# Mamba-2 chunks: the C-B scores are copied to SBUF in bf16 by ScalarE, and VectorE multiplies the decays by the copy

## The chip, the cores and the metric

The kernel runs on all 8 cores of one Trainium2 chip, each core on its own batch entry (2048 prompt rows) and 16 of the 128 samples. The metric is the device time in microseconds of the slowest core. Engines: PE is TensorE, ACT is ScalarE, DVE is VectorE, POOL is GpSimd, SP is SyncE.

## What is computed

Two layers of a hybrid recurrent model. The change lies in layer 0, in the Mamba-2 branch, which goes through the sequence in chunks of 128 rows. Cut to that:

```python
cb = einsum('bctgn,bcsgn->bctsg', cc, bc)             # C-B scores of a chunk, one 128x128 matrix a group g
wts = cb[..., None] * exp(seg) * dtc[:, :, None]      # seg: differences of the summed decays, -inf above the diagonal
y_diag = einsum('bctsgh,bcsghp->bctghp', wts, xc)     # 8 heads h a group, 64 columns p a head
st = einsum('bcsgn,bcsgh,bcsghp->bcghpn', bc, exp(a_last - acs) * dtc, xc)
s = exp(a_last) * s + st                              # the state, from chunk to chunk
y_off = einsum('bctgn,cbghpn,bctgh->bctghp', cc, s_start, exp(acs))
y = (y_diag + y_off + D * x) * silu(z); y = y * rsqrt(mean(y * y) + eps) * norm_w
```

## The kernel before, in words

A core works through its 2048 rows in two passes (`ps` 0 and 1) of 1024 rows. In each pass stage a makes the projections and the recurrent branch, stage b the Mamba-2 chunks with the output projections laid between them, then come a seam, layer 1 and another seam. All activations are kept in SBUF; the weights stream through a ring of eight slots.

Stage b has 16 units m in a pass, one for each of 8 chunks (`j`) and 2 groups of heads (`g`). Each engine has an order of its own for the steps of all units, written down as a table of due times (`CHUNK_B`, `Z_B`, `OUT_B`, `ONCE_B`) that `b_order` sorts; the engines meet only through semaphores, and each runs its own list strictly in order. The steps of one unit:

- PE `seg`: the differences of the summed decays of 8 heads, 128x1024, into a pair of PSUM banks; ACT `seg` takes their exponential into the bf16 tile `Ee[g]` (line 1601).
- PE `xt`: five transposes (x in four blocks, and B) and the C-B scores `pb[:, 320:448]` into one bank of their own (group X, line 1021 and 1022). There is a single such bank, so the transposes of the next unit wait until this one is declared empty. ACT `xt` copies the x part to `xtm[g]` (line 1594) and the B part to `btm[g]` (line 1595).
- DVE `xd`: two multiplications by step size and decay, `xdt` and `xdt2` (lines 2122 and 2125). DVE `w`: `Ee` times the scores, the same 128x128 matrix for all 8 heads (line 2113). DVE `s2`: the state's update (lines 2131 and 2137), which needs PE's `S` (line 1054).
- PE `yd` (lines 1063 and 1064) and `yo` (line 1070); DVE `y1` and `yz` (lines 2143, 2151 and 2156) scale, add and multiply by the SiLU of z; ACT `sq` (lines 1618 to 1622) makes the norm's factor; DVE `yn` (line 2162) applies it; PE `yt` (line 1077) transposes; ACT `yt` (line 1634) copies the result to `mixT`.
- ACT `sb` (line 1613) casts the state for the next unit's `yo`. For every second unit PE and ACT also make z (lines 1044 and 1608). The output projection lies between: its first half on PE at line 957, its second at line 1097, added to `hT` by DVE at lines 2029 and 2046.

PE's `S` and `yt` share bank 7. In the steady part DVE's round is y1, yn of the unit before, yz, s2 of the next unit, then xd and w of the one after that; ACT's is sq, z, yt, seg, xt, sb.

Semaphore values: `signal.up(ps, m, k)` names an increment, `signal.at(ps, m, k)` is the wait for it. `bank.empty(engine, ...)` ties the bank's release to the latest increment of that engine. In stage b, tiles are laid out by a running address, up to `xbc_at`, where `xbcT` begins.

Of the kernel before, what the change touches and what calls it, by code (L numbers as in the profile page):

```python
# [6 lines left out]
F32, BF16 = mybir.dt.float32, mybir.dt.bfloat16  # L7
AF = mybir.ActivationFunctionType
ALU = mybir.AluOpType
# [413 lines left out]
def write_program(counts):  # L423
# [5 lines left out]
    with ExitStack() as es:  # L429
        pe, act, dve = Engine(nc.tensor), Engine(nc.scalar), Engine(nc.vector)  # L430
# [54 lines left out]
        scratch = keep.at  # L485
# [13 lines left out]
        r = Region(mix_at)  # L499
        ss2 = r.take("ss2", [16, 3 * 1536])  # L500
        ss3 = r.take("ss3", [16, 1024])
        r = Region(scratch + 12480)
        xin = [r.take(f"xin{i}", [128, 4, 1024]) for i in range(2)]
        wnf = r.take("wnf", [128, 1024])
        r = Region(scratch + 12480)
        f2r = [r.take(f"f2r{i}", [16, w]) for i, w in enumerate((1024, 1024, 1536, 1024, 1024, 1536))]
        so = r.take("so", [128, 8, 128])
        r = Region(scratch + 12480 + 32768)
        xsn = r.take("xsn", [16, 1024])
        r = Region(scratch)  # L510
# [10 lines left out]
        for i in range(2):  # L521
            bx.append(r.take(f"bx{i}", [128, 3 + TH], BF16))
            bcs.append(r.take(f"bcs{i}", [128, NS]))
            dgB.append(r.take(f"dgB{i}", [128, 4, 128], BF16))
        xbc_at = scratch + 50240
        r = Region(xbc_at)
        xbcT = r.take("xbcT", [128, 12, TH], BF16)
        assert r.at <= limit
        r = Region(scratch)
# [4 lines left out]
        never = r.take("never", [128, 128], BF16)  # L534
        dtaB = r.take("dtaB", [128, NCH, 16], BF16)
        dtaN = r.take("dtaN", [128, NCH, 16], BF16)
        Sb, Ee, xtm, btm, xdt, xdt2, ytmp, yy, ynb, ssq = ([] for _ in range(10))
        for i in range(2):
            Sb.append(r.take(f"Sb{i}", [128, 512], BF16))
            Ee.append(r.take(f"Ee{i}", [128, 8, 128], BF16))  # L540
            xtm.append(r.take(f"xtm{i}", [128, 512], BF16))
            btm.append(r.take(f"btm{i}", [128, 128], BF16))
            xdt.append(r.take(f"xdt{i}", [128, 512], BF16))
            xdt2.append(r.take(f"xdt2{i}", [128, 512], BF16))
            ytmp.append(r.take(f"ytmp{i}", [128, 512]))
            yy.append(r.take(f"yy{i}", [128, 512]))
            ynb.append(r.take(f"ynb{i}", [128, 512], BF16))
            ssq.append(r.take(f"ssq{i}", [128, 2]))
# [3 lines left out]
        r = Region(scratch)  # L552
        pin_c = r.take("pin_c", [128, 8, 256])
        r = Region(scratch + 8320)
        pTl_c = r.take("pTl_c", [128, 2, NCOL], BF16)
        pin, pTl = (pin_b, pin_c), (pTl_b, pTl_c)
        r = Region(scratch)
# [29 lines left out]
        r = Region(samples_at)  # L587
# [8 lines left out]
        r = Region(samples_at)  # L596
        s_E = r.take("s_E", [16, 1024])
        s_bct = r.take("s_bct", [16, 512])
        r = Region(samples_at + 10240)
# [5 lines left out]
        r = Region(samples_at)  # L605
        vst = [r.take(f"vst{i}", [128, 128]) for i in range(2)]
        r = Region(scratch)
        ss1 = r.take("ss1", [16, 3 * 1024])
        r = Region(samples_at)
        yo = [r.take(f"yo{i}", [128, 1024]) for i in range(3)]  # L610
        assert r.at <= kept
        r = Region(seam_at)
# [8 lines left out]
        r = Region(square_at)  # L621
# [749 lines left out]
        def scalar_program():  # L1371
            A = nc.scalar
# [183 lines left out]
            def branch_b(ps):  # L1556
                for st, m in b_order(ps, "act"):
                    if st == "sf":
                        act.wait_ge(*p_smp.at("ss"))
                        pb = bank.of("s_ss")  # L1560
                        A.activation(out=s_rs[:], in_=pb[:, 0:32], func=AF.Ln, scale=1.0 / 512.0, bias=EPS).then_inc(*a_smp.up("ln"))
                        bank.empty(act, "s_ss")
                        act.wait_ge(*a_smp.at("ln"))
                        A.activation(out=s_rs[:], in_=s_rs[:], func=AF.Exp, scale=-0.5).then_inc(*a_smp.up("rs"))
                        continue
                    if st == "dec":
                        act.wait_ge(*p_dec.at(ps))
                        pb = bank.of("dec", ps)
                        A.activation(out=eall[:].rearrange("p a j h -> p (a j h)"), in_=pb[:, 0:384], func=AF.Exp).then_inc(*a_dec.up(ps))
                        bank.empty(act, "dec", ps)  # L1570
                        continue
                    if st == "hq":
                        h_bf16(ps, 0, 0, m)
                        continue
                    if st == "pt":
                        p_block(ps, 0, m)
                        continue
                    if st == "zs":
                        act.wait_ge(*p_z.at("s", m))
                        pb = bank.of("zs", m)  # L1580
                        A.activation(out=szT[:, 4 * m:4 * m + 4, :], in_=pb[:, 0:64].rearrange("p (i b) -> p i b", b=16), func=AF.Silu).then_inc(*a_z.up("s", m))
                        bank.empty(act, "zs", m)
                        continue
                    j, g = divmod(m, 2)
                    if st == "xt":
                        act.wait_ge(*p_xt.at(ps, m))
                        if m > 1:
                            act.wait_ge(*p_yd.at(ps, m - 2))
                            act.wait_ge(*p_S.at(ps, m - 2))
                        if j == 0:  # L1590
                            A.copy(out=Sb[g][:], in_=Sssm[:, 512 * g:512 * (g + 1)]).then_inc(*a_Sb.up(ps, m))
                        pb = bank.of("xt", ps, m)
                        pv = pb.bitcast(BF16)
                        A.copy(out=xtm[g][:], in_=pv[:, 0:512]).then_inc(*a_xt.up(ps, m, 0))
                        A.copy(out=btm[g][:], in_=pv[:, 512:640]).then_inc(*a_xt.up(ps, m, 1))
                    elif st == "seg":
                        act.wait_ge(*p_seg.at(ps, m))
                        if m > 1:
                            act.wait_ge(*p_yd.at(ps, m - 2))
                        pb = bank.of("seg", ps, m)  # L1600
                        A.activation(out=Ee[g][:].rearrange("p h t -> p (h t)"), in_=pb, func=AF.Exp).then_inc(*a_seg.up(ps, m))  # L1601
                        bank.empty(act, "seg", ps, m)
                    elif st == "z":
                        act.wait_ge(*p_z.at(ps, m))
                        if m > 0:
                            act.wait_ge(*d_yz.at(ps, m - 1))
                        pb = bank.of("z", ps, m)
                        A.activation(out=sz[:].rearrange("p a f -> p (a f)"), in_=pb, func=AF.Silu).then_inc(*a_z.up(ps, m))
                        bank.empty(act, "z", ps, m)
                    elif st == "sb" and j < NCH - 1:  # L1610
                        act.wait_ge(*d_S.at(ps, m))
                        act.wait_ge(*p_yo.at(ps, m))
                        A.copy(out=Sb[g][:], in_=Sssm[:, 512 * g:512 * (g + 1)]).then_inc(*a_Sb.up(ps, m + 2))
                    elif st == "sq":
                        act.wait_ge(*d_yz.at(ps, m))
                        if m > 1:
                            act.wait_ge(*d_yn.at(ps, m - 2))
                        A.activation(out=ytmp[g][:], in_=yy[g][:], func=AF.Square, accum_out=ssq[g][:, 0:1]).then_inc(*a_sqz.up(ps, m))
                        act.wait_ge(*a_sqz.at(ps, m))
                        A.activation(out=ssq[g][:, 1:2], in_=ssq[g][:, 0:1], func=AF.Ln, scale=1.0 / 512.0, bias=EPS).then_inc(*a_rz.up(ps, m, 0))  # L1620
                        act.wait_ge(*a_rz.at(ps, m, 0))
                        A.activation(out=ssq[g][:, 1:2], in_=ssq[g][:, 1:2], func=AF.Exp, scale=-0.5).then_inc(*a_rz.up(ps, m))
                    elif st == "yt":
                        act.wait_ge(*p_yt.at(ps, m))
                        pb = bank.of("yt", ps, m)
                        if (ps, m) == (1, 0):
                            act.wait_ge(*d_smp.at("y", 31))
                            for k in range(2):
                                act.wait_ge(*sS_out[k].at(30 + k))
                        if m == 1:  # L1630
                            act.wait_ge(*p_out.at("ab_out", ps, 0, 7))
                            if ps == 0:
                                act.wait_ge(*p_out.at("ab_outs", 0, 7))
                        A.copy(out=mixT[:, b_slot(4 * g):b_slot(4 * g) + 4, j * 128:(j + 1) * 128], in_=pb.bitcast(BF16)[:, 0:512].rearrange("p (c t) -> p c t", t=128)).then_inc(
                            *a_yt.up(ps, m))
                        bank.empty(act, "yt", ps, m)
# [202 lines left out]
        def vector_program():  # L1839
# [241 lines left out]
            def branch_b(ps):  # L2081
                for st, m in b_order(ps, "dve"):
# [24 lines left out]
                    hs = slice(8 * g, 8 * g + 8)  # L2107
                    Sg = Sssm[:, 512 * g:512 * (g + 1)]
                    if st == "w":
                        dve.wait_ge(*a_xt.at(ps, m, 1))  # L2110
                        dve.wait_ge(*a_seg.at(ps, m))
                        pb = bank.of("xt", ps, m)
                        V.tensor_tensor(out=Ee[g][:], in0=Ee[g][:], in1=pb[:, 320:448].unsqueeze(1).to_broadcast([128, 8, 128]), op=ALU.mult).then_inc(*d_W.up(ps, m))
                        bank.empty(dve, "xt", ps, m)
                    elif st == "xd":
                        dve.wait_ge(*a_xt.at(ps, m, 0))
                        dve.wait_ge(*a_dec.at(ps))
# [582 lines left out]
```

## Time and profile before

| | |
|---|---|
| median of 3 runs | 1790.9 us |
| lowest and highest | 1789.2 and 1802.82 us |
| the profiled execution, span of the slowest core | 1792.5 us |
| spans of all cores in it | 1768.3 to 1792.5 us |
| busy, share of the span | PE 85%, DVE 70%, ACT 65%, POOL 17% |

The profile is of one execution, on core 0, which was the slowest; its page gives the span and no separate time for it. Busy shares are averages over stages with different limits. All rows below are of core 0. A duration is that of an instruction; two instructions of one engine may overlap by a little, so what one costs its engine is better read as the distance from its start to the next one's.

### The profile page before, as it was taken

How to read it: one execution, taken by the hardware profiler on the slowest of the kernel's cores; microseconds unless marked ns; L12 is line 12 of the kernel's file. 1: busy time of each engine (PE TensorE's matmuls, PEld its weight loads, DVE VectorE, ACT ScalarE, POOL GpSimd, SP SyncE). 2: the span in 40 equal slices, each digit the busy share in tenths (PEclk: the TensorE clock that was granted, in tenths of full speed). 3: DMA queues.
4: the chain of work that ended last, by engine and by line, in shares of the span. 5: the costliest groups of instructions: out<-in, count | busy, mean ns of one | idle time of the engine just before them, and what ended most of it. 6: DMA issues, size and time to landing. Idle time of an engine off the chain costs nothing.

```text
span 1792.5 us, 32144 instructions; the slowest of 8 cores (1768.3 to 1792.5 us)
## 1 busy us (share of the span) xinstructions
PE 1529.4 (85%) x10788; PEld 859.6 (48%) x10970; DVE 1262.9 (70%) x1912; ACT 1166.7 (65%) x1776; POOL 311.3 (17%) x265
## 2 busy tenths in 40 slices
PE   5999797799899998789699888879888889888598
PEld 4444354444555555435344344544545555545345
DVE  4566578836888768836688858856677886777656
ACT  3788647826788667826388737756588875578433
POOL 1000000002342243200366600001111111111100
PEclk8999999989999999989799989989999999999699
DMA  9233730256484565655535461034867676757413
GB/s 192 34 38 43 121 48 1 35 85 81 67 118 66 91 84 87 117 139 104 129 78 112 99 119 24 1 68 56 131 115 131 117 143 122 112 125 152 114 28 110
DMA packets 230869, 162.97 MB, mean 91 GB/s; under 512 B 8547, under 2 KB 222863, under 8 KB 230646
## 3 DMA queue, kind: packets, MB, share of 16 engines
q0 software_dynamic: 114448, 80.26, 34.3%
q1 hardware_dynamic: 116262, 80.66, 16.5%
q8 instruction: 92, 1.51, 0.4%
q14 instruction: 67, 0.55, 0.1%
HBM read 205.65 MB, written 35.82 MB: 135 GB/s over the span
## 4 chain that ended last, share of the span: by engine, by line
PE 54%; DVE 18%; issue 11%; ACT 8%; DMA 7%; POOL 1%; SPq 1%; DVEq 1%; ACTq 0%; POOLq 0%; another core or an unknown queue 0%
PE pb L787 17%; PE pb L1097 7%; PE pb L957 6%; PE pb L1140 5%; PE pb L1261 4%; DMA wb<-ab_w_out 2%; DVE c_U L2335 2%; PE pb L776 2%; PE pb L1044 2%; DVE c_B L2273 2%; DVE hs_lm L2295 1%; DVE xnT L1888 1%; DVE c_At L2314 1%; ACT hs_S L1782 1%; DMA y_p<-yo 1%
## 5 line engine op out<-in xcount | busy, mean ns | idle before, releaser
L787 PE MATMUL pb<-xnT,wb 128*128 128x512 bf16 x2360 | 546.3, 384 | 26.9 <-DVE xnT L1888 6.7
L787 PEld LDWEIGHTS pb<-xnT,wb 128*128 128x128 bf16 x2432 | 235.0, 99 | 301.2 <-issue 41.2
L1097 PE MATMUL pb<-mixT,wb 128*128 128x512 bf16 x498 | 120.8, 401 | 13.4 <-DVE mixT L2367 8.1
L957 PE MATMUL pb<-mixT,wb 128*128 128x512 bf16 x497 | 115.2, 388 | 16.3 <-DMA wb<-ab_w_out 13.4
L1261 PE MATMUL pb<-wb,xnT 128*128 128x256 bf16 x1024 | 123.1, 281 | 1.6 <-ACT rstd L1430 1.6
L1140 PE MATMUL pb<-xnT,wb 128*128 128x512 bf16 x498 | 118.7, 379 | 2.4 <-DVE hT L2046 1.6
L1261 PEld LDWEIGHTS pb<-wb,xnT 128*128 128x128 bf16 x1024 | 102.6, 101 | 20.0 <-issue 2.0
L2415 POOL DMA_DIRECT2D wb<-c_w_in x64 | 57.3, 900 | 270.7 <-PE pb L776 142.8
L2335 DVE SCALAR_TENSOR_TENSOR c_U<-c_U,c_sce,pb 128x128 f32<-128x128 f32 x224 | 77.7, 347 | 24.0 <-DVE c_U L2335 0.9
L2046 DVE TENSOR_TENSOR hT<-hT,pb 128x1024 f32<-128x1024 f32 x32 | 39.0, 1219 | 72.4 <-PE pb L1097 70.2
L1097 PEld LDWEIGHTS pb<-mixT,wb 128*128 128x128 bf16 x512 | 51.8, 102 | 78.5 <-issue 26.7
L957 PEld LDWEIGHTS pb<-mixT,wb 128*128 128x128 bf16 x512 | 50.2, 99 | 74.8 <-issue 20.4
L1640 ACT CAST xnT<-hT 128x1024 bf16<-128x1024 f32 x32 | 33.4, 1047 | 72.7 <-DVE hT L2046 72.7
L2273 DVE TENSOR_TENSOR_SCAN c_B<-onesF,c_g 128x1024 f32<-128x1024 f32 x32 | 74.1, 2316 | 7.8 <-ACT c_g L1732 7.8
L2463 POOL TENSOR_TENSOR hs_S<-hs_S,hs_eg 128x1024 f32<-128x1024 f32 x16 | 31.5, 1967 | 267.5 <-ACT hs_eg L1754 232.0
L1140 PEld LDWEIGHTS pb<-xnT,wb 128*128 128x128 bf16 x512 | 49.7, 98 | 58.1 <-issue 2.0
L2029 DVE TENSOR_TENSOR hT<-hT,pb 128x1024 f32<-128x1024 f32 x32 | 39.0, 1219 | 52.4 <-PE pb L957 52.4
L1601 ACT ACTIVATE Ee<-pb 128x1024 bf16<-128x1024 f32 x32 | 32.8, 1024 | 60.4 <-PE pb L1034 60.0
L1803 ACT ACTIVATE c_osq<-pb 128x512 bf16<-128x512 f32 x64 | 34.9, 594 | 56.0 <-PE pb L1312 56.0
L2322 DVE TENSOR_TENSOR hs_S<-hs_S,pb 128x1024 f32<-128x1024 f32 x32 | 39.0, 1221 | 43.4 <-ACT hs_S L1782 26.9
L2177 DVE TENSOR_TENSOR plesg<-plesg,pb 128x512 f32<-128x512 f32 x64 | 43.7, 683 | 36.4 <-ACT plesg L1670 31.9
L1670 ACT ACTIVATE plesg<-pb 128x512 f32<-128x512 f32 x64 | 37.6, 593 | 42.9 <-PE pb L1140 30.8
(349 smaller groups left out, 3473.0 us busy)
## 6 DMA issues: line engine op xcount, KB each, us to landing
wb<-c_w_in POOLq DMA_DIRECT2D x64, 512.0 KB, 10.0
wb<-ab_w_in POOLq DMA_DIRECT2D x18, 1024.0 KB, 13.3
hs_S<-sc SPq DMA_DIRECT2D x32, 512.0 KB, 5.5
cs<-hs_S SPq DMA_DIRECT2D x32, 512.0 KB, 3.8
xin<-xp SPq DMA_DIRECT2D x4, 2048.0 KB, 14.5
wb<-ab_w_out POOLq DMA_DIRECT2D x8, 1024.0 KB, 14.4
wb<-ple_gate POOLq DMA_DIRECT2D x8, 1024.0 KB, 9.3
wb<-c_w_out POOLq DMA_DIRECT2D x8, 1024.0 KB, 11.8
```

The source lines that it names most:

```text
L787: i = T.matmul(pb[:, 512 * u:512 * u + 512], lhsT=wt[:, kc, fcol:fcol + 128], rhs=xnT[:, kc, 512 * u:512 * u + 512], start=kc == 0, stop=k ...
L957: i = T.matmul(pb[:, t0:t0 + 512], lhsT=w[:, k, (c % 4) * 128:(c % 4) * 128 + 128], rhs=mixT[:, slots[k], t0:t0 + 512], start=k == 0, stop ...
L1097: i = T.matmul(pb[:, 512 * c:512 * c + 512], lhsT=w[:, k, f0:f0 + 128], rhs=mixT[:, slot(k), 512 * u:512 * u + 512], start=k == 0, stop=k ...
L1140: i = T.matmul(pb, lhsT=weight(key)[:, kc, (c % 4) * 128:(c % 4 + 1) * 128], rhs=xnT[:, kc, 512 * u:512 * u + 512], start=kc == 0, stop=kc ...
L1261: i = T.matmul(pb[:, j * 256:(j + 1) * 256], lhsT=xnT[:, kc, t0:t0 + 128], rhs=wv[:, kc, :], start=kc == 0, stop=kc == 7)
L2029: V.tensor_tensor(out=hT[:, c, 0:TH], in0=hT[:, c, 0:TH], in1=pb, op=ALU.add).then_inc(*d_out.up(name, ps, half, c))
L2046: V.tensor_tensor(out=h2, in0=h2, in1=pb.rearrange("p (c t) -> p c t", t=512), op=ALU.add).then_inc(*d_out.up(name, ps, 1, c2, u))
L2177: V.tensor_tensor(out=plesg[c % 2][:], in0=plesg[c % 2][:], in1=pb, op=ALU.mult).then_inc(*d_ple.up(ps, layer, u, c, 0))
L2273: V.tensor_tensor_scan(out=c_B[s][:], data0=onesF[:, 0:1].to_broadcast([128, TH]), data1=c_g[s][:, 0:TH], initial=0.0, op0=ALU.mult, op1=A ...
L2322: V.tensor_tensor(out=hs_S[:, 8 * u:8 * u + 8, :], in0=hs_S[:, 8 * u:8 * u + 8, :], in1=pb.rearrange("p (b v) -> p b v", v=128), op=ALU.ad ...
L2335: V.scalar_tensor_tensor(out=c_U[:, j, :], in0=c_U[:, j - 1, :] if j else Sc[:, h, :], scalar=c_sce[s][:, j:j + 1], in1=pb[:, j * 128:(j + ...
L2415: G.dma_start(out=weight(key), in_=src).then_inc(*w_in[PLACES[done][0]].up(key))
```

## The change

After its two copies out of the bank, ACT makes a third one, of the scores, into a new bf16 tile `cbm[g]` in SBUF, and the bank is declared empty by it. DVE's `w` waits for this third copy in place of the second, reads `cbm[g]` in place of the bank, and no longer declares the bank empty. `xbcT` begins 320 bytes further on, to make room. The engines' tables of due times are the same.

```diff
--- before.py
+++ after.py
@@ -522,7 +522,7 @@
             bx.append(r.take(f"bx{i}", [128, 3 + TH], BF16))
             bcs.append(r.take(f"bcs{i}", [128, NS]))
             dgB.append(r.take(f"dgB{i}", [128, 4, 128], BF16))
-        xbc_at = scratch + 50240
+        xbc_at = scratch + 50560
         r = Region(xbc_at)
         xbcT = r.take("xbcT", [128, 12, TH], BF16)
         assert r.at <= limit
@@ -534,12 +534,13 @@
         never = r.take("never", [128, 128], BF16)
         dtaB = r.take("dtaB", [128, NCH, 16], BF16)
         dtaN = r.take("dtaN", [128, NCH, 16], BF16)
-        Sb, Ee, xtm, btm, xdt, xdt2, ytmp, yy, ynb, ssq = ([] for _ in range(10))
+        Sb, Ee, xtm, btm, cbm, xdt, xdt2, ytmp, yy, ynb, ssq = ([] for _ in range(11))
         for i in range(2):
             Sb.append(r.take(f"Sb{i}", [128, 512], BF16))
             Ee.append(r.take(f"Ee{i}", [128, 8, 128], BF16))
             xtm.append(r.take(f"xtm{i}", [128, 512], BF16))
             btm.append(r.take(f"btm{i}", [128, 128], BF16))
+            cbm.append(r.take(f"cbm{i}", [128, 128], BF16))
             xdt.append(r.take(f"xdt{i}", [128, 512], BF16))
             xdt2.append(r.take(f"xdt2{i}", [128, 512], BF16))
             ytmp.append(r.take(f"ytmp{i}", [128, 512]))
@@ -1593,6 +1594,8 @@
                         pv = pb.bitcast(BF16)
                         A.copy(out=xtm[g][:], in_=pv[:, 0:512]).then_inc(*a_xt.up(ps, m, 0))
                         A.copy(out=btm[g][:], in_=pv[:, 512:640]).then_inc(*a_xt.up(ps, m, 1))
+                        A.copy(out=cbm[g][:], in_=pb[:, 320:448]).then_inc(*a_xt.up(ps, m, 2))
+                        bank.empty(act, "xt", ps, m)
                     elif st == "seg":
                         act.wait_ge(*p_seg.at(ps, m))
                         if m > 1:
@@ -2107,11 +2110,9 @@
                     hs = slice(8 * g, 8 * g + 8)
                     Sg = Sssm[:, 512 * g:512 * (g + 1)]
                     if st == "w":
-                        dve.wait_ge(*a_xt.at(ps, m, 1))
+                        dve.wait_ge(*a_xt.at(ps, m, 2))
                         dve.wait_ge(*a_seg.at(ps, m))
-                        pb = bank.of("xt", ps, m)
-                        V.tensor_tensor(out=Ee[g][:], in0=Ee[g][:], in1=pb[:, 320:448].unsqueeze(1).to_broadcast([128, 8, 128]), op=ALU.mult).then_inc(*d_W.up(ps, m))
-                        bank.empty(dve, "xt", ps, m)
+                        V.tensor_tensor(out=Ee[g][:], in0=Ee[g][:], in1=cbm[g][:].unsqueeze(1).to_broadcast([128, 8, 128]), op=ALU.mult).then_inc(*d_W.up(ps, m))
                     elif st == "xd":
                         dve.wait_ge(*a_xt.at(ps, m, 0))
                         dve.wait_ge(*a_dec.at(ps))
```

## Rows read from the trace of the kernel before

**Rows 1.** The page's first line, and the shares of the chain that ended last

```profile
span 1792.5 us, 32144 instructions; the slowest of 8 cores (1768.3 to 1792.5 us)
...
PE 54%; DVE 18%; issue 11%; ACT 8%; DMA 7%; POOL 1%; SPq 1%; DVEq 1%; ACTq 0%; POOLq 0%; another core or an unknown queue 0%
```

**Rows 2.** Stretches, first pass: length; PE, PEld, DVE, ACT, POOL busy (count); clock; DMA

```profile
258.00:272.00 14.00, 11.03 (x147) 7.21 (x147) 11.96 (x18) 9.24 (x20) 0.88 (x1) 1.00 0.50 78
272.00:286.00 14.00, 10.38 (x78) 6.00 (x76) 12.79 (x19) 10.80 (x21) 0.00 (x0) 0.76 0.00 1
286.00:307.00 21.00, 14.52 (x157) 8.89 (x158) 18.40 (x27) 17.84 (x31) 0.00 (x0) 1.00 0.00 1
307.00:342.00 35.00, 32.45 (x255) 18.45 (x261) 31.06 (x43) 26.37 (x50) 0.00 (x0) 1.00 0.01 2
342.00:360.00 18.00, 9.87 (x105) 6.42 (x103) 14.71 (x21) 13.17 (x26) 1.57 (x2) 0.81 0.56 88
```

**Rows 3.** The same view, two stretches of the second pass

```profile
1115.00:1135.00 20.00, 14.19 (x137) 8.82 (x138) 18.34 (x27) 16.89 (x30) 0.00 (x0) 0.91 0.00 1
1135.00:1171.00 36.00, 33.59 (x257) 19.04 (x261) 30.73 (x43) 26.51 (x50) 0.00 (x0) 0.96 0.00 1
```

**Rows 4.** DVE's timeline: start, duration, line, operation, tiles (us)

```profile
266.12 1.21 DVE L2113 TENSOR_TENSOR Ee<-Ee,pb 128x1024 bf16<-128x1024 bf16 x1
267.25 0.68 DVE L2143 TENSOR_TENSOR ytmp<-pb,eall 128x512 f32<-128x512 f32 x1
...
272.98 1.21 DVE L2113 TENSOR_TENSOR Ee<-Ee,pb 128x1024 bf16<-128x1024 bf16 x1
```

**Rows 5.** Pieces of the chain, both passes: start, length, what

```profile
266.12 1.21 DVE Ee L2113
...
348.84 0.80 DVE Ee L2113
...
1092.59 1.21 DVE Ee L2113
...
1106.33 0.17 ACT btm L1595
1106.50 0.51 ACT Sb L1613
...
1178.13 0.45 DVE Ee L2113
```

**Rows 6.** Line 2113 alone, two stretches: length, DVE busy (count); clock; DMA

```profile
258.00:360.00 102.00, 14.55 (x12) 0.93 0.17 27
1086.00:1190.00 104.00, 14.57 (x12) 0.91 0.17 27
```

**Rows 7.** Groups on DVE by shape, whole span: busy us, mean ns | idle before

```profile
L2301 DVE SCALAR_TENSOR_TENSOR c_q<-c_q,c_B 128x1024 bf16<-128x1024 bf16 x32 | 39.4, 1233 | 3.0 <-ACT c_B L1762 2.9
L2113 DVE TENSOR_TENSOR Ee<-Ee,pb 128x1024 bf16<-128x1024 bf16 x32 | 38.8, 1213 | 0.0
...
L2151 DVE TENSOR_TENSOR yy<-ytmp,pb 128x512 f32<-128x512 f32 x32 | 22.0, 688 | 7.5 <-DVE ytmp L2143 7.5
...
L1991 DVE CAST xcb<-xc 128x1024 bf16<-128x1024 f32 x8 | 5.5, 685 | 3.0 <-ACT xc L1518 3.0
```

**Rows 8.** The group of the B part's copy on ACT

```profile
L1595 ACT COPY btm<-pb 128x128 bf16<-128x128 bf16 x32 | 9.0, 282 | 0.0
```

**Rows 9.** ACT's timeline; in brackets its idle time before, and what ended it

```profile
264.50 0.28 ACT L1595 COPY btm<-pb 128x128 bf16<-128x128 bf16 x1
264.65 0.64 ACT L1613 CAST Sb<-Sssm 128x512 bf16<-128x512 f32 x1
...
270.28 0.63 ACT L1618 ACTIVATE ytmp<-yy 128x512 f32<-128x512 f32 x1 [0.89 <-DVE yy L2156]
...
282.07 1.02 ACT L1601 ACTIVATE Ee<-pb 128x1024 bf16<-128x1024 f32 x1 [2.04 <-PE pb L1034]
```

**Rows 10.** Who waited for whom from 258 to 360 us: total us, times, longest

```profile
PE pb L1021 <- DVE Ee L2113: 3.1, 4, 1.3
```

## The prediction, made before the changed kernel was run

> **What bounds the kernel now.** I read the page's first line and the chain's shares first: the slowest core spans 1792.5 us, and over the whole span the chain that ended last lies 54% on PE, 18% on DVE and only 8% on ACT [rows 1]. So a saving on DVE is worth something only where the chain is on DVE. The change touches one stage, the Mamba-2 chunks, which runs twice, about 206 to 360 us and 1040 to 1190 us. Up to 258 us (1086 us in the second pass) PE holds the stage with the output projection's first half. From there on the second view, busy time by stretch, shows who is full [rows 2, 3]. From 258 to 307 us DVE is busy 43.15 of 49 us, about 88%, PE 35.93 and ACT 37.88. From 307 to 342 us PE is busy 32.45 of 35 us and holds the stage, with DVE close behind at 31.06. From 342 to 360 us DVE leads again. The second pass repeats it: 1115 to 1135 us has DVE at 18.34 of 20, and 1135 to 1171 us has PE at 33.59 of 36.
>
> The third view is DVE's timeline in the first of these stretches [rows 4]. DVE goes round one chunk in 6.86 us (266.12 to 272.98 us) with no wait worth the name. One step of that round is the multiplication that the change alters (W below, line 2113), which begins 1.13 us before the step behind it. The fourth view is the chain, which says in which chunks W stands on the path: five times in each pass, ten in all; the first and last of each pass are shown [rows 5]. In all there are 32 W of 1.21 us, and 12 in each pass lie in the stretches where DVE is near full [rows 6]; the other eight lie under PE's output projection and are worth nothing. In the last two pieces shown the chain enters W halfway, but the step behind still starts 1.13 us after W's start, so they count in full.
>
> **The change, part by part.**
>
> W itself. Before, its factor is read from PSUM in fp32; after, all three operands are bf16 in SBUF. No DVE row of this trace has two inputs that are both bf16 and both in SBUF, so I bound it. One end: nothing changes. Row c_q is the nearest in kind: two SBUF inputs, the first bf16 but the second fp32, 1233 ns for 1024 columns, and W itself takes 1213 [rows 7]. So SBUF alone buys nothing. The other end: DVE handles two columns per step. That it can do so on 1024 columns with a bf16 result is shown by the cast to xcb, 685 ns [rows 7]. A two-input operation on half as many columns, yy at 512, takes 688 ns, which is what W would then cost: twice the speed on the columns and the same fixed part. I take 0.69 us, since xcb and yy meet there. Each W then saves 1213 less 690, 0.52 us.
>
> What the pages say of it. The Trainium skill, "VectorE: DVE Perf Modes", section "The perf-mode tier table", gives a tensor_tensor twice the rate when all tensors are 16-bit in SBUF and the single rate with any PSUM operand; "Vector Engine (DVE) Microarchitecture Reference", section 5.1, says that a row read again and again still gets it. By its formula a W of 1024 columns would be an estimated 691 ns. The same first page, section "Rules for kernel authors", speaks against the change: copy out of PSUM first only if many operations will use the copy, and here one does. By that rule the change would give at most 32 x (0.52 - 0.28) = 7.7 us, summed over both engines' time and not over the path.
>
> Counted on the path: 10 x 0.52 = 5.2 us saved.
>
> The added copy on ScalarE (ACT). 32 copies of 128x128, PSUM fp32 to bf16. The trace has the same shape from the same bank, btm from bf16, at 282 ns [rows 8]; whether the source is fp32 I take to matter little. Its price in ACT's queue is less than its duration: btm starts at 264.50 and the next operation at 264.65 us, 0.15 us later [rows 9]. Bounds 0.15 and 0.28 us each, 4.8 to 9.0 us of ACT in all, about 3.6 to 6.7 of it in the 24 chunks that matter. Cover: in the DVE-held stretches ACT is busy 17.84 of 21 us, 85% [rows 2], so 5.83 us of each 6.86 us round. With the copy it is 5.98 to 6.11 us. DVE's new round is 6.86 less 0.52, 6.34 us. ACT gets to 94 to 96% of that round and is still not the bound; ACT's own waits inside the round, 0.89 and 2.04 us [rows 9], shrink. If that cover is gone, each of the 24 chunks pays up to 0.28 us.
>
> The added wait. W now waits for the third copy and no longer for the second. Behind W on DVE stand y1, yn, yz and the state update, and PE's yd waits for W. In the round shown, btm is copied at 264.50 and takes 0.28, so the new copy would end at about 264.93 us, and W starts at 266.12 us, behind the two xdt operations. The margin is 1.2 us and the wait costs nothing. Even where DVE stands waiting for xtm, those two operations, some 1.4 us, cover it.
>
> What stands behind the copy in ACT's order: the cast of the state to Sb (PE's yo waits for it), the square, log and exp of the norm, the copy of the transposed output that frees bank 7 (PE's S waits for it), the next exponential. Each comes 0.15 us later. Once in the chain they stand directly on the path: at 1106.33 us btm and then Sb [rows 5]. I charge 0.15 us.
>
> The bank. It is now freed by ACT's copy instead of by W. PE's next transposes waited for W four times from 258 to 360 us, 3.1 us in all [rows 10]. Those stalls lie beside DVE's full rounds, not on the chain, so I count nothing for them (bounds 0 and 3.1 us a pass).
>
> The memory shift. xbcT begins 320 bytes higher and two small tiles are added; no instruction or transfer changes by it, nothing.
>
> Sum: -5.2 + 0.15, some 5.0 us less on a span of 1792.5. The page gives only the span for the profiled execution, 1.6 us above the median 1790.9 of the three timed runs, so I carry the difference over unchanged: 1790.9 - 5 = 1786 us, 0.3%. What is late next: in the 258 to 307 us stretches ACT's table loads around the SiLU, then PE; from 307 us on PE, as now.
>
> **The rivals.**
>
> Larger gain: the whole of both stretches moves. All 24 W count, 24 x 0.52 = 12.5 us, giving 1778 us. For it: DVE is over 85% busy even where PE leads; and PE's clock is 0.76 from 272 to 286 us, after PE had stood waiting for DVE [rows 2]. Its matmuls there run partly at 1.2 GHz instead of 2.4. Shorter waits could keep the clock up. Against it: from 307 to 342 and 1135 to 1171 us PE is 93% busy, and a faster DVE cannot shorten that.
>
> Next wait takes over: W is fast, but in each round PE's in-order queue (yt waits for the state update, S for bank 7) or ACT at 94 to 96% takes up what was saved. Then 0 to 2 us are left, about 1790 us. For it: the chain changes engine often, and PE's and ACT's own orders are fixed by tables that the change doesn't move. Against it: in DVE's round no wait of size is seen, so these chains have slack there today.
>
> Slower, the copy for nothing: W stays at 1.21 us, so the change doesn't do what it says, while ACT carries the copy. The place is the PE-held stretches and the starts where ACT's queue feeds PE (yt's copy before S, Sb before yo); the price is up to 0.28 us in each of 24 chunks, 6.7 us, 1797.6 us at the most, and I take 0.2 us each, 4.8 us, 1795.7 us. It decides at 10 x (1.213 - w) = 4.8 us, so with that price on the path any W above about 0.73 us makes the kernel slower. Against it: in the DVE-held rounds ACT could only hold the round with a copy of over 1.03 us (6.86 less 5.83), so the price can be paid only where ACT feeds PE.
>
> **How the numbers follow.** Forecast 0.52 (own range 1783 to 1789), larger gain 0.16, next wait takes over 0.18, slower 0.14. The range reaches from nearly the whole larger gain to the slower case: 1777 to 1796. One per cent is 17.9 us, about what a measurement of this kernel can tell from no change. None of the cases reaches it: 12.5 us with both of the clock's and the stalls' bonuses might (0.04), a slower case that also costs clock (0.03); within 1% 0.93.
>
> **What would show it.** W's row at about 690 ns and 32 copies at about 280 ns; DVE's round near 6.3 us in the first held stretch; no wait of PE's transposes for W; chain pieces of PE in the 307 to 342 us part of the same length. The prediction is wrong if W stays near 1.2 us, if ACT becomes what DVE waits for in the round, or if the PE-held stretches shorten too.

## The result, and the profile of the changed kernel

The changed kernel takes 0.996 of the time before, 95% interval 0.9941 to 0.9978: some 7 us less, between 4 and 10.5. Its median is 1787.6 us against 1794.9 us over eleven runs of each, the ratio being of undisturbed runs alone. The prediction of 5 us less lies inside the interval.

The page of the changed kernel, first line and shares of the chain, beside [rows 1]:

```profile
span 1783.6 us, 32360 instructions; the slowest of 8 cores (1765.8 to 1783.6 us)
...
PE 57%; DVE 15%; issue 10%; ACT 9%; DMA 6%; POOL 2%; SPq 1%; DVEq 0%; ACTq 0%; POOLq 0%
```

DVE has lost share of the chain, 18% to 15%, and PE and ACT have gained it. Groups by shape, busy us and mean ns, beside [rows 7] and [rows 8]:

```profile
L2115 DVE TENSOR_TENSOR Ee<-Ee,cbm 128x1024 bf16<-128x1024 bf16 x32 | 21.9, 685 | 0.0
...
L1597 ACT CAST cbm<-pb 128x128 bf16<-128x128 f32 x32 | 9.4, 295 | 0.0
L1596 ACT COPY btm<-pb 128x128 bf16<-128x128 bf16 x32 | 9.0, 282 | 0.0
```

W has gone from 1213 to 685 ns, and 32 copies of 295 ns have come. DVE's timeline in a held stretch of the second pass, beside [rows 4]; the brackets give idle time before and what ended it:

```profile
1115.01 0.69 DVE L2123 TENSOR_TENSOR xdt<-xtm,dtt 128x512 bf16<-128x512 bf16 x1 [0.31 <-ACT xtm L1595]
...
1116.41 0.69 DVE L2115 TENSOR_TENSOR Ee<-Ee,cbm 128x1024 bf16<-128x1024 bf16 x1
1117.02 0.68 DVE L2144 TENSOR_TENSOR ytmp<-pb,eall 128x512 f32<-128x512 f32 x1
...
1122.74 0.69 DVE L2115 TENSOR_TENSOR Ee<-Ee,cbm 128x1024 bf16<-128x1024 bf16 x1
```

The round from one W to the next is 6.33 us where it was 6.86, and W now begins 0.61 us before the next step where it was 1.13: in this round all of the 0.52 us comes through. But in the first line, a round earlier, DVE stands 0.31 us waiting for ACT's copy of x. ACT's timeline shows what the new copy costs there, beside [rows 9]:

```profile
304.22 0.58 ACT L1595 COPY xtm<-pb 128x512 bf16<-128x512 bf16 x1
304.68 0.28 ACT L1596 COPY btm<-pb 128x128 bf16<-128x128 bf16 x1
304.84 0.30 ACT L1597 CAST cbm<-pb 128x128 bf16<-128x128 f32 x1
305.00 0.65 ACT L1616 CAST Sb<-Sssm 128x512 bf16<-128x512 f32 x1
```

From its start to the next one's it takes 0.16 us, half its duration. The chain at the same place (start, length, what), beside [rows 5]:

```profile
299.19 0.88 ACT L1611
...
300.49 0.89 ACT sz L1611
301.41 0.59 ACT mixT L1637
...
302.24 0.38 PE pb L1055
...
304.22 0.58 ACT xtm L1595
304.80 0.17 ACT btm L1596
304.97 0.17 ACT cbm L1597
305.14 0.51 ACT Sb L1616
```

Where ACT makes z (for every second unit), the chain here goes through ACT: table load, SiLU, the copy of the transposed output, PE's S, and after the next exponential the three copies one behind the other. The new copy stands on the chain here with 0.17 us. Who waited for whom, from 200 to 360 us (total, times, longest), the changed kernel and then the kernel before:

```profile
PE pb L1078 <- DVE Sssm L2138: 7.8, 5, 2.0
PE pb L1055 <- ACT mixT L1637: 5.6, 6, 2.0
```

```profile
PE pb L1077 <- DVE Sssm L2137: 9.7, 5, 2.1
...
PE pb L1054 <- ACT mixT L1634: 3.2, 3, 1.9
```

PE's transposes of x and B no longer wait for W; [rows 10] has no counterpart. PE's `yt` waits 1.9 us less for DVE's state update, and `S` waits 2.4 us more for ACT. The latter is so on every core: 3.2 to 4.6 us before, 5.2 to 5.9 in the changed kernel. The stretches, beside [rows 2] and [rows 3]:

```profile
272.00:286.00 14.00, 10.90 (x118) 6.65 (x117) 12.13 (x20) 12.05 (x26) 0.00 (x0) 1.00 0.00 1
286.00:307.00 21.00, 15.89 (x154) 9.51 (x151) 18.57 (x30) 18.60 (x37) 0.00 (x0) 0.92 0.01 2
307.00:342.00 35.00, 32.64 (x260) 18.34 (x261) 28.11 (x41) 26.89 (x51) 0.00 (x0) 1.00 0.01 1
```

ACT (fourth figure) and DVE (third) are now equally busy from 272 to 307 us. These rows are of core 1, the slowest in this run, and the kernel before is shown on core 0, whose stage begins at nearly the same time (215.7 and 215.8 us).

**The stage alone.** The cores of one run differ from each other by 18 us (1765.8 to 1783.6), more than what is to be explained, so I measured the stage on every core: from the first matmul of the output projection's first half (line 957 before, 958 after), which follows the wait for its weights, to the end of the last yn (line 2162, 2163 after). On core 0 before that is 215.83 to 359.75 us, 143.9 us. The table has the median of eight cores, each from its own timeline, and in the middle the parts between starts of yn: its 2nd to its 9th start, seven rounds that DVE held before, and its 9th to its 13th, four rounds in which PE does the output projection's second half.

| profiled run | stage, pass 1 and 2 | seven rounds | four rounds under PE | rest of the kernel |
|---|---|---|---|---|
| before | 144.0, 142.7 | 48.5, 50.2 | 35.3, 35.1 | 1495.9 |
| changed | 140.3, 139.6 | 45.2, 48.2 | 34.6, 34.7 | 1494.5 |
| changed, once more (e9_again) | 140.4, 139.6 | 45.1, 49.0 | 35.3, 34.7 | 1494.0 |

The stage lost 3.7 and 3.1 us, 6.8 in all, and its repeat 3.7 and 3.0. That agrees with the 7 us of the timed runs. The seven rounds give 3.3 and 2.0 (1.2 in the repeat), the end of the stage 0.2 and 0.6; the rest is small shifts, not placed.

Each row is one execution, and its cores differ: the first pass of the stage takes 138.3 to 142.4 us in the changed kernel and 138.4 to 143.8 us in its repeat. A difference of under 1 us a pass between two rows is therefore no finding by itself. The parts of the second pass are looser still: its third round lasts 7.69 us on core 1 of the changed kernel and 8.89 on core 0, and e2_slow_w below has 52.2 us in the seven rounds although its stage is as long as before.

Round by round, the same median of eight cores (us; the W of the round is on the chain of core 0 before, or not):

| | 1 | 2 | 3 | 4 | 5 | 6 | 7 |
|---|---|---|---|---|---|---|---|
| first pass, W on that chain | yes | yes | no | no | yes | yes | no |
| before | 6.92 | 6.85 | 6.85 | 6.95 | 7.16 | 6.85 | 6.85 |
| changed | 6.39 | 6.44 | 6.93 | 6.33 | 6.33 | 6.33 | 6.33 |
| once more | 6.39 | 6.49 | 6.93 | 6.33 | 6.33 | 6.33 | 6.33 |
| second pass, W on that chain | yes | no | no | yes | yes | yes | no |
| before | 6.86 | 8.24 | 7.64 | 6.85 | 6.85 | 6.85 | 6.85 |
| changed | 6.33 | 7.72 | 7.67 | 6.33 | 6.83 | 6.33 | 6.33 |
| once more | 6.33 | 7.72 | 7.64 | 6.33 | 6.33 | 6.56 | 6.93 |

Most rounds shorten by W's 0.52 us or about that. The third round of each pass does not shorten at all.

### The profile page after: what moved, and what is told of

It is laid out like the page before. It is cut to its first block, busy times and chain, and to the rows that moved or that the text cites. A ratio compares the mean times of both kernels' runs of the same rounds, so it can differ in the third digit from the quotient of the medians.

```text
span 1783.6 us, 32360 instructions; the slowest of 8 cores (1765.8 to 1783.6 us)
## 1 busy us (share of the span) xinstructions
PE 1552.0 (87%) x10970; PEld 859.8 (48%) x10970; DVE 1247.6 (70%) x1912; ACT 1171.6 (66%) x1808; POOL 308.2 (17%) x265
## 4 chain that ended last, share of the span: by engine, by line
PE 57%; DVE 15%; issue 10%; ACT 9%; DMA 6%; POOL 2%; SPq 1%; DVEq 0%; ACTq 0%; POOLq 0%
PE pb L788 18%; PE pb L1098 7%; PE pb L958 6%; PE pb L1141 6%; PE pb L1262 4%; PE pb L1045 2%; DMA wb<-ab_w_out 2%; PE pb L777 2%; DVE c_U L2336 2%; DVE c_B L2274 2%; DVE hs_lm L2296 1%; DVE c_At L2315 1%; ACT hs_S L1785 1%; DVE xnT L1891 1%; PE pb L902 1%
## 5 line engine op out<-in xcount | busy, mean ns | idle before, releaser
L788 PE MATMUL pb<-xnT,wb 128*128 128x512 bf16 x2432 | 559.3, 384 | 17.6 <-DVE xnT L1891 6.0
L1098 PE MATMUL pb<-mixT,wb 128*128 128x512 bf16 x512 | 123.0, 402 | 13.3 <-DVE mixT L2368 8.1
L958 PE MATMUL pb<-mixT,wb 128*128 128x512 bf16 x512 | 117.0, 385 | 11.1 <-DMA wb<-ab_w_out 9.9
L1141 PE MATMUL pb<-xnT,wb 128*128 128x512 bf16 x512 | 120.9, 379 | 1.6 <-DVE hT L2049 1.6
L2416 POOL DMA_DIRECT2D wb<-c_w_in x64 | 57.3, 900 | 274.8 <-PE pb L777 142.4
L2032 DVE TENSOR_TENSOR hT<-hT,pb 128x1024 f32<-128x1024 f32 x32 | 39.0, 1220 | 52.2 <-PE pb L958 52.2
L1750 ACT CAST vtm<-pb 128x1024 bf16<-128x1024 f32 x32 | 32.2, 1006 | 51.6 <-PE pb L1262 51.6
## 6 DMA issues: line engine op xcount, KB each, us to landing
wb<-ab_w_out POOLq DMA_DIRECT2D x8, 1024.0 KB, 12.5
```

The source lines that it names most:

```text
L788: i = T.matmul(pb[:, 512 * u:512 * u + 512], lhsT=wt[:, kc, fcol:fcol + 128], rhs=xnT[:, kc, 512 * u:512 * u + 512], start=kc == 0, stop=k ...
L958: i = T.matmul(pb[:, t0:t0 + 512], lhsT=w[:, k, (c % 4) * 128:(c % 4) * 128 + 128], rhs=mixT[:, slots[k], t0:t0 + 512], start=k == 0, stop ...
L1098: i = T.matmul(pb[:, 512 * c:512 * c + 512], lhsT=w[:, k, f0:f0 + 128], rhs=mixT[:, slot(k), 512 * u:512 * u + 512], start=k == 0, stop=k ...
L1141: i = T.matmul(pb, lhsT=weight(key)[:, kc, (c % 4) * 128:(c % 4 + 1) * 128], rhs=xnT[:, kc, 512 * u:512 * u + 512], start=kc == 0, stop=kc ...
L2032: V.tensor_tensor(out=hT[:, c, 0:TH], in0=hT[:, c, 0:TH], in1=pb, op=ALU.add).then_inc(*d_out.up(name, ps, half, c))
L2416: G.dma_start(out=weight(key), in_=src).then_inc(*w_in[PLACES[done][0]].up(key))
```

## The experiments

Theory 1: the gain is W's duration in the rounds that DVE holds, and the copy is covered by ACT's slack. Rivals: the early release of the bank gives part of it; or the copy costs on ACT's path and takes part of it. In the results, the first figure is the ratio to the kernel before with its interval, then the stage in both passes as above (before: 144.0 and 142.7 us; changed: 140.3 and 139.6). Each ratio is to runs of the kernel before taken beside it.

**e1_copy_only: the copy without its use.**

```diff
+    A.copy(out=cbm[g][:], in_=pb[:, 320:448])
...
     dve.wait_ge(*a_xt.at(ps, m, 2))
+    V.tensor_tensor(out=Ee[g][:], in0=Ee[g][:], in1=pb[:, 320:448]..., op=ALU.mult)
+    bank.empty(dve, "xt", ps, m)
```

> The copy alone: ACT makes the third copy, W waits for it but still multiplies by the scores in PSUM, and DVE still frees the bank. Theory 1 (the gain is W's duration in the rounds that DVE holds; the copy lies under ACT's slack): W stays at 1.21 us, DVE's round at 6.86 us, and the time is that of before plus 0 to 0.5 us. Rival (ACT's queue is on the path, the copy costs): up to 0.15 to 0.2 us in each of 24 units, 3.6 to 4.8 us slower than before.

Measured: 0.9982 (0.9956 to 1.0007); stage 144.5 and 142.5 us, that is +0.5 and -0.2.

```profile
L2115 DVE TENSOR_TENSOR Ee<-Ee,pb 128x1024 bf16<-128x1024 bf16 x32 | 38.9, 1214 | 0.0
...
L1597 ACT CAST cbm<-pb 128x128 bf16<-128x128 f32 x32 | 9.4, 295 | 0.0
```

The copy is there and costs nothing that shows. The rival's 3.6 to 4.8 us (a ratio of 1.0020 to 1.0027) lie outside the interval. The shift of `xbcT` is in this kernel too, so it is not what made the changed one faster.

**e2_slow_w: everything but the faster W.**

```diff
-    V.tensor_tensor(out=Ee[g][:], in0=Ee[g][:], in1=cbm[g][:]..., op=ALU.mult)
+    V.tensor_tensor(out=Ee[g][:], in0=Ee[g][:], in1=mle[:]..., op=ALU.mult)
```

> The whole change, but W multiplies by a constant fp32 tile of the same shape in SBUF instead of by the bf16 copy, so the scores are left out of the product. It has the copy, the wait and the early release of the bank, but not the faster W. Theory 1: W takes 1.21 us and the time is that of before, within 1 us. Rival (the early release of the bank is worth something of itself, since PE's transposes waited 3.1 us a pass for W): 2 to 4 us faster than before with W as slow as ever.

Measured: 0.9994 (0.9980 to 1.0008); stage 144.3 and 142.8 us.

```profile
L2115 DVE TENSOR_TENSOR Ee<-Ee,mle 128x1024 bf16<-128x1024 bf16 x32 | 39.0, 1219 | 0.0
```

With both inputs in SBUF and one of them fp32, W is as slow as from PSUM. So the place alone does not make W fast; the type of the copy is needed. Whether the type alone would do, with a bf16 operand in PSUM, no run here shows. (The row prints the type of the first input only.) The early release of the bank shows no gain by itself. The rival's 2 to 4 us would be 0.9989 to 0.9978, and the interval excludes only the far end of that, above 3.6 us; against the rest speaks the stage, at +0.3 and +0.1 us.

**e3_dve_frees: the change with the bank released late.**

```diff
-    bank.empty(act, "xt", ps, m)
...
     V.tensor_tensor(out=Ee[g][:], in0=Ee[g][:], in1=cbm[g][:]..., op=ALU.mult)
+    bank.empty(dve, "xt", ps, m)
```

> The whole change, but the bank is declared empty by DVE behind W, as before. Theory 1: W at 0.69 us, DVE's round at 6.33 us, and the same 7 us gain as the whole change, within 1 us. Rival (the bank): 2 to 3 us of the 7 us gain are missing, and PE's transposes are again seen waiting for W.

Measured, the ratio resting on three runs: 0.9959 (0.9942 to 0.9977); stage 141.0 and 140.5 us; the seven rounds 45.2 and 48.2 us, exactly those of the change. PE's wait for W is back, 1.1 us from 200 to 360 us:

```profile
PE pb L1022 <- DVE Ee L2114: 1.1, 2, 0.8
```

The stage is 0.6 and 0.9 us longer than with the early release, which neither the timed runs nor the spread of the cores can resolve. The seven rounds give the rival nothing; over the whole stage its 2 to 3 us are not seen, but up to 1.5 us may be the bank's.

**e4_dve_copies: DVE makes the copy.**

```diff
-    A.copy(out=cbm[g][:], in_=pb[:, 320:448]).then_inc(*a_xt.up(ps, m, 2))
...
+    V.tensor_copy(out=cbm[g][:], in_=pb[:, 320:448]).then_inc(*d_W.up(ps, m, "c"))
+    dve.wait_ge(*d_W.at(ps, m, "c"))
```

> DVE makes the copy itself, just ahead of W, and waits for it; ACT's queue is as before. A 128x128 cast takes DVE about 0.22 us by its rows, and a wait for its own result about 0.24 us more, so the round is 6.86 - 0.52 + 0.46 = 6.80 us. Theory 1: 24 units x 0.06 or less, 0 to 1.5 us faster than before. Rival (ACT's extra copy holds the whole change back, so that relieving ACT pays): as fast as the whole change, 7 us, or faster.

Measured: 1.0002 (0.9988 to 1.0015); stage 143.5 and 142.9 us. DVE's timeline:

```profile
270.32 0.28 DVE L2114 CAST cbm<-pb 128x128 bf16<-128x128 f32 x1
270.71 0.69 DVE L2117 TENSOR_TENSOR Ee<-Ee,cbm 128x1024 bf16<-128x1024 bf16 x1
...
277.04 0.28 DVE L2114 CAST cbm<-pb 128x128 bf16<-128x128 f32 x1
```

The round is 6.72 us: the copy takes 0.39 us from its start to W's and eats three quarters of what W saves. That the copy is on ACT is what makes the change pay: relieving ACT of it gave nothing that made up for this.

**e5_extra_act: how much slack ACT has left.**

```diff
+    act.wait_ge(*a_xt.at(ps, m - 1, 3))           # from the second unit on: its own copy of the unit before
+    A.copy(out=spare[:], in_=pb[:, 320:352])
     A.copy(out=cbm[g][:], in_=pb[:, 320:448])
```

> The whole change with one more small copy on ACT in each unit: 32 of the 128 score columns from PSUM into a spare tile, ahead of the copy that W waits for, about 0.2 us of ACT. Theory 1 (ACT still has slack in DVE's new 6.33 us round): the time of the whole change plus 0 to 1 us, DVE's seven held rounds of a pass no longer than 45.2 and 48.2 us. Rival (ACT is next behind DVE, and what is left of the forecast's 3.6 us a pass is lost to it): each of 24 units pays 0.1 to 0.2 us, 2.4 to 4.8 us above the whole change.

Measured: 0.9970 (0.9949 to 0.9990); stage 141.1 and 140.1 us, +0.7 and +0.5 on the change; the seven rounds 45.2 and 49.1 us. ACT's timeline:

```profile
301.86 0.22 ACT L1600 CAST spare<-pb 128x32 bf16<-128x32 f32 x1
301.93 0.31 ACT L1601 CAST cbm<-pb 128x128 bf16<-128x128 f32 x1
```

The small copy lasts 0.22 us but takes only 0.07 to 0.08 us of ACT's queue, and not the 0.2 us that both theories reckoned with: 24 of them are 1.8 us, below the rival's 2.4. The stage is 1.2 us longer, which the spread of the cores does not tell from nothing or from the whole 1.8. So this run does not decide how much slack ACT has left. The seven rounds of the second pass are longer than theory 1's 48.2 us; the repeat e9_again has them at 49.0 too, so that difference is not shown to be the extra copy's.

**e6_merged: one copy of x and B in place of two.**

```diff
-    A.copy(out=xtm[g][:], in_=pv[:, 0:512])
-    A.copy(out=btm[g][:], in_=pv[:, 512:640])
+    A.copy(out=xtm[g][:], in_=pv[:, 0:640])      # btm[g] is xtm[g][:, 512:640]
```

> The whole change, and ACT copies the x part and the B part in one operation of 640 columns into one tile: one operation fewer a unit, so ACT has about as much to do as before the change, but DVE's first use of x waits for the longer copy. Theory 1 (ACT has slack): the time of the whole change within 1 us. Rival (ACT is next behind DVE): 2 to 3 us faster than the whole change.

Measured: 0.9974 (0.9960 to 0.9988); stage 141.8 and 140.1 us, +1.5 and +0.5. The stage is longer, which neither theory had; the timed runs do not tell it from the change (0.9960), but the rival's 2 to 3 us less are not there.

```profile
301.62 0.69 ACT L1595 COPY xtm<-pb 128x640 bf16<-128x640 bf16 x1
302.19 0.28 ACT L1596 CAST cbm<-pb 128x128 bf16<-128x128 f32 x1
```

The merged copy takes ACT 0.57 us to the next start, the two took 0.62 (304.22 to 304.84 us above): only 0.05 us is saved, while DVE gets x 0.11 us later (0.69 against 0.58). DVE's waits for x from 258 to 360 us, in the kernel before, in the changed one and here:

```profile
DVE xdt L2122 <- ACT xtm L1594: 0.9, 2, 0.5
```

```profile
DVE xdt L2123 <- ACT xtm L1595: 1.5, 3, 0.5
```

```profile
DVE xdt L2122 <- ACT xtm L1595: 1.9, 3, 0.6
```

**e7_half_w: is DVE still what holds?**

```diff
-    V.tensor_tensor(out=Ee[g][:], in0=Ee[g][:], in1=...[128, 8, 128], op=ALU.mult)
+    V.tensor_tensor(out=Ee[g][:, 0:4, :], in0=Ee[g][:, 0:4, :], in1=...[128, 4, 128], op=ALU.mult)
```

> The whole change, but W multiplies only 4 of the 8 heads, so the scores are left out for the other four. W takes about 0.42 us instead of 0.69. Theory 1 (DVE still holds these rounds): another 0.26 us in each of 14 rounds, 3 to 4 us faster than the whole change, DVE's round at 6.07 us. Rival (PE's order or ACT already holds the round at 6.33 us): under 1.5 us faster, and DVE is seen waiting in the round.

Measured: 0.9962 (0.9938 to 0.9987); stage 140.3 and 137.7 us.

```profile
L2115 DVE TENSOR_TENSOR Ee<-Ee,cbm 128x512 bf16<-128x512 bf16 x32 | 13.4, 418 | 0.0
```

The seven rounds fall to 44.0 and 46.7 us, by 1.1 and 1.5 where 7 x 0.27 = 1.9 were possible, and the four rounds under PE grow from 34.6 and 34.7 to 35.5 and 35.0. What is left is 1.9 us in the second pass and nothing in the first, and the timed runs show nothing of it (0.9962 against 0.9960). In the first pass every second round does fall to 6.06 us; those that follow a round in which ACT begins z's SiLU stay at 6.25 to 6.53 us, and the last four of the second pass at 6.3 to 6.5. So of theory 1's 3 to 4 us the stage shows about half, and DVE is the bound in only part of the rounds now.

**e9_again and e8_yt_before_z: is ACT's order what is late next?**

```diff
-    (m + Z_B[engine] if m else -1.90, "z", m)
+    (m + Z_B[engine] + (0.1423 if engine == "act" and m >= 4 else 0.0) if m else -1.90, "z", m)
```

> The whole change once more, unaltered, as the measure for the run beside it. Both theories: 7 us faster than before, within 2 us.

> The whole change, and from unit 4 on ACT copies the transposed output (line 1637) ahead of z's table load and SiLU instead of behind them. In the changed kernel PE's S waits about 5 us a pass, six times, for that copy, and the chain runs through it. Theory (that order is what is late next): S's wait falls below 1.5 us a pass and the kernel is 1 to 3 us faster than the whole change. Rival (z's SiLU, the next exponential and the copy of x then come 0.6 to 1.2 us later and DVE waits for those): within 1 us of the whole change, or slower by up to 3 us.

Measured: the change once more 0.9960 (0.9929 to 0.9990); with the other order 1.0051 (1.0018 to 1.0085), stage 148.8 and 147.8 us, 8 us longer in each pass, 16 us in all. Both theories missed: the first in direction, the rival in size, since it allowed 3 us. Waits from 200 to 360 us:

```profile
ACT mixT L1637 <- PE pb L1078: 15.1, 8, 4.1
...
DVE xdt L2123 <- ACT xtm L1595: 3.9, 6, 1.2
...
DVE yy L2157 <- ACT sz L1611: 3.4, 5, 0.9
...
PE pb L1055 <- ACT mixT L1637: 1.3, 2, 1.1
```

PE's wait at S for the copy comes to 1.3 us here, as the theory had it. But ACT, strictly in order, now stands 15.1 us (6.0 in the changed kernel) waiting for PE's transposes with z's SiLU held up behind it, and DVE waits both for z and for x. The time that ACT has to spare is not at that point of its queue. Of the 16 us, 9.3 are in the two times four rounds under PE (39.4 and 39.2 us).

## Why the prediction held, and where it missed

**W's price.** The bound below, 0.69 us from the cast and the 512-column row, was the one that came: 685 ns. That a single fp32 input undoes it is shown by e2. The step from the bound to the forecast was a choice of the better end, and the rows of before could not have told the two ends apart.

**The copy.** 282 ns and 0.15 us in the queue were taken; 295 ns and 0.16 us were measured. Its cover is shown by e1: nothing lost while DVE's round is 6.86 us.

**The count on the path.** I took ten W, those that lie on core 0's chain, and said that the other 14 would count for nothing. This step was wrong in kind and, as a sum, near by luck. In kind: of the six rounds in the table whose W is off that chain, four shortened by 0.5 us or more (three in the repeat). The chain changes engine within a stretch in which DVE runs without a wait, and where it leaves DVE the W there count all the same once the others shorten too. By luck: the chains of the other seven cores of the same execution pass through 9 to 12 W, so the same rule read on another core gives 4.7 to 6.2 us.

As sums: eight of the ten W lie in the seven rounds, so the forecast had 4.2 us there, and 5.3 came (4.5 in the repeat), of 14 x 0.52 = 7.3. Two lie in the end of the stage (its part after the 13th yn), 1.0 us forecast, and 0.8 came in both runs. For the four rounds under PE I had none: 0.7 and 0.3 us came, and the first is missing in the repeat. The W term was 5.2 us, the sum 5.0, and the stage measures 6.8 for the whole change, but the timed interval of 4 to 10.5 us holds both, so the missing 1.8 us is not shown as a size. One reading behind the count was wrong too: in the last two pieces of [rows 5] the chain enters W at its start (348.84 and 1178.13 us are where W starts) and leaves it early. The next step still starts 1.13 us after W's start, so the sum does not change.

**The charge of 0.15 us.** I found one place where ACT's copies stand on the chain; after the change there are five over both passes on core 1, 0.17 us each, 0.85 us. And where 5.3 and not 7.3 us came from the seven rounds, ACT is seen: DVE's waits for x from 258 to 360 us went from 0.9 us in two to 1.5 us in three, and one round of the second pass in which DVE had run without waiting for x, 7.64 us (its yn from 1103.50 to 1111.14), did not shorten at all: 7.69 us (1097.80 to 1105.49). DVE's xdt there, in the timeline of the kernel before and then of the changed one (time, duration, and in brackets a wait and its releaser):

```profile
1106.43 0.69 DVE L2122 TENSOR_TENSOR xdt<-xtm,dtt 128x512 bf16<-128x512 bf16 x1
```

```profile
1101.31 0.69 DVE L2123 TENSOR_TENSOR xdt<-xtm,dtt 128x512 bf16<-128x512 bf16 x1 [0.63 <-ACT xtm L1595]
```

The wait of 0.63 us for ACT's copy of x takes up what W saved in that round. The chain of the kernel before went through ACT there already ([rows 5], 1106.33 us): ACT's copies and DVE were both just in time, so a faster W had nothing to give. The cover by ACT's slack was reckoned from a mean busy share, 5.83 of 6.86 us, and a mean does not show such a round. The prediction had named ACT's table loads as what is late next in these stretches, and charged nothing for it.

**Its own signs.** Two of the signs by which the prediction called itself wrong are there in part: DVE waits for ACT in some rounds, and some rounds under PE shorten. The second of the four goes from 8.54 to 8.06 us in both passes. But the third goes from 8.79 and 8.61 to 9.09 us and gives most or all of that back, as a stretch held by PE would.

**The bank** was counted at nothing: e3 bears it out for the seven rounds; over the stage up to 0.6 and 0.9 us may be its share, within the prediction's bounds of 0 and 3.1 us a pass, and that stays open.

**The rivals.** That the next wait takes all is refuted by the stage's 6.8 us. It does take a part, and it seems to take more of a further saving: of another 0.27 us a round, 3.7 us in all, e7's stage kept 1.9 and its timed runs nothing that shows. The larger gain of 12.5 us needed PE's rounds to shorten by half a microsecond each; over four of them they shortened by 0.7 and 0.3 us at the most. The slower case needed a W that stays at 1.21 us; e1 shows that even then the copy would not have cost 4.8 us.

**The pages.** The Trainium skill's "VectorE: DVE Perf Modes" has its formula in the section "The TRN2 errata — SBUF-src ops pay a fixed extra latency per instruction": (N + 151)/0.96 ns for an fp32 tensor_tensor of N columns. Worked out with half the columns it gave the estimate of 691 ns; the trace agrees with 685. The Trainium skill's same page, section "What auto-detection actually checks", asks for every tensor to be 16-bit before a tensor_tensor runs at the double rate; e2's 1219 ns with one fp32 input agrees. Its section "Rules for kernel authors", in the Trainium skill as well, advises to copy out of PSUM first if many operations will use the copy. With the copy on the engine that uses it, e4 agrees: it gains nothing (1.0002). Here the copy went to another engine with slack, and the measurement decides for it.

## What to carry to other kernels

Where an engine runs round after round without a wait, count a saving in each of its rounds, not only in those where the chain of one core names it, and read the chain of more than one core. Then take off the rounds in which another engine comes just in time, which a mean busy share does not show. A copy that only serves to change an operand's type pays when another engine has the slack to make it. Here it lay, in that engine's order, behind the copy that DVE waits for first; the other order was not run. And an engine's free time is worth something only at the place in its queue where it occurs.

## What the runs showed of the hardware

DVE's two-input multiplication of 1024 columns takes 1213 ns with the second input in PSUM in fp32, 1219 ns with it in SBUF in fp32, and 685 ns with both in SBUF in bf16; 512 columns take 418 ns then. On ACT a copy of 128 columns from PSUM lasts 282 to 295 ns but takes 0.16 us of the queue behind another one, and one of 32 columns lasts 215 ns and takes 0.08 us; merging 128 columns into the copy of 512 before them saves 0.05 us. On DVE the same copy takes 284 ns, and 0.39 us up to the operation that waits for it.
